# Router logits in two banks, gate sums on another engine, and earlier requests for the first expert's weights

**Trace summary.** One profiled execution on the slowest core, in us unless ns is written; L12 is line 12 of the kernel. 1 busy time (PEld: TensorE's weight loads), 2 busy tenths in 40 slices (PEclk: granted clock), 3 DMA queues, 4 the chain that ended last, 5 costly groups with the idle time before them and its releaser, 6 DMA issues.

```text
span 2057.3 us, 39422 instructions
## 1 busy us (share of the span) xinstructions
PE 1983.8 (96%) x15010; PEld 1852.7 (90%) x15010; DVE 778.3 (38%) x1950; ACT 660.3 (32%) x1124; POOL 202.2 (10%) x210
## 2 busy tenths in 40 slices
PE   6999999998699999999999999999999999999997
PEld 5677788877689999999999999999999999999997
DVE  4343467423455445554455442222222222221114
ACT  4222345323155444554555441111111111111113
POOL 0000000001111111111111111111111111110010
PEclk9999989999799999999999999999999999999999
DMA  5223834132799899988999898878888877777765
GB/s 189 74 77 130 266 87 108 54 103 93 275 366 325 296 321 331 330 305 315 322 333 321 297 327 298 288 278 285 288 279 288 269 249 263 254 251 249 267 233 194
DMA packets 241867, 507.96 MB, mean 247 GB/s; under 512 B 13703, under 2 KB 14343, under 8 KB 241792
## 3 DMA queue, kind: packets, MB, share of 16 engines
q1 hardware_dynamic: 224704, 457.91, 63.3%
q0 software_dynamic: 16000, 47.31, 8.1%
q10 hardware_dynamic: 1120, 2.16, 0.3%
HBM read 469.55 MB, written 46.33 MB: 251 GB/s over the span
## 4 chain that ended last, share of the span: by engine, by line
PE 77%; DMA 1%; DVE 1%; issue 1%; ACT 1%; SPq 0%; POOL 0%; DVEq 0%; ACTq 0%; POOLq 0%
PE ps L1834 45%; PE ps L1843 12%; PE ps L1884 3%; PE ps L1882 3%; PE ps L1883 3%; PE ps L1816 3%; PE ps L1725 2%; PE ps L1912 1%; PE ps L1727 1%; PE ps L1726 1%; DMA weights<-in_w_down 1%; PE ps L1749 1%; PE ps L1804 1%; PE ps L1737 0%; PE ps L1888 0%
## 5 line engine op out<-in xcount | busy, mean ns | idle before, releaser
L1834 PE MATMUL ps<-xg,weights 128*128 128x128 f32 (+3 forms) x8192 | 975.5, 281 | 0.7 <-DVE xg L1154 0.7
L1834 PEld LDWEIGHTS ps<-xg,weights 128*128 128x128 f32 x8192 | 968.0, 191 | 2.7 <-issue 1.1
L1843 PE MATMUL ps<-hidden,weights 128*128 128x136 f32 (+2 forms) x2048 | 271.8, 286 | 0.0
L1843 PEld LDWEIGHTS ps<-hidden,weights 128*128 128x128 f32 x2048 | 258.7, 190 | 0.0
L1624 DVE TENSOR_SCALAR glu<-ps,b_up_t 128x128 f32<-128x128 f32 (+3 forms) x256 | 74.1, 352 | 480.3 <-PE ps L1834 480.3
L1348 ACT ACTIVATE glu_sigmoid<-glu 128x512 f32<-128x512 f32 (+3 forms) x64 | 42.1, 658 | 491.8 <-DVE glu L1624 491.8
L1264 POOL DMA_INDIRECT acc_d<-y_rows,row_index_now x62 | 92.4, 1490 | 923.9 <-ACT y_rows L1390 417.2
L1610 DVE TENSOR_TENSOR w_down_rest<-weights,w_down_rest 128x1024 fp32r<-128x1024 f32 x128 | 148.1, 1219 | 32.2 <-ACT w_down_rest L1333 32.2
L1339 ACT ACTIVATE weights_r<-weights 128x1024 fp32r<-128x1024 f32 x128 | 129.5, 1050 | 11.0 <-DVE w_down_rest L1610 7.5
L1333 ACT ACTIVATE w_down_rest<-weights 128x1024 fp32r<-128x1024 f32 x128 | 124.2, 1041 | 12.6 <-DMA weights<-in_w_down 12.6
L1629 DVE TENSOR_SCALAR lin<-ps,b_up_t 128x128 f32<-128x128 f32 (+3 forms) x256 | 74.1, 352 | 113.5 <-PE ps L1834 111.9
(11 more groups left out here) (258 smaller groups left out, 2094.4 us busy)
## 6 DMA issues: line engine op xcount, KB each, us to landing
weights<-in_w_up SPq DMA_DIRECT2D x128, 2048.0 KB, 8.8
weights<-in_w_down SPq DMA_DIRECT2D x64, 2048.0 KB, 9.8
weights<-in_w_in SPq DMA_DIRECT2D x3, 2048.0 KB, 9.4
xt<-in_x SPq DMA_DIRECT2D x8, 512.0 KB, 4.4
qk_d<-stage_rounded SPq DMA_DIRECT2D x16, 256.0 KB, 2.5
qk_d<-stage_rest SPq DMA_DIRECT2D x16, 256.0 KB, 2.8
q_stack<-qk_d SPq DMA_DIRECT2D x16, 256.0 KB
k_stack<-qk_d SPq DMA_DIRECT2D x16, 256.0 KB
```

Of the source, the lines that this page charges most:

```text
L1834: last = pe.matmul(o, raw[c][:, k, t * P:(t + 1) * P], xg[:, k, 0:w], start=(k == 0), stop=(k == KT - 1))
L1843: last = pe.matmul(o, raw[c][:, k, t * P:(t + 1) * P], hid[:, k, 0:w], start=(k == 0), stop=(k == KT - 1))
```

**Timings so far.**

| what | before |
|---|---|
| median of three runs | 2060.66 us |
| profiled execution | 2058.92 us |
| its span | 2057.3 us |
| TensorE busy | 1983.8 us (96%) |
| VectorE busy | 778.3 us (38%) |
| ScalarE busy | 660.3 us (32%) |
| GpSimd busy | 202.2 us (10%) |
| data moved | 507.96 MB, mean 247 GB/s |

**Computes.**

```python
x = x + jnp.concatenate([y_pool, y_attn], axis=-1) @ w_out[l]
h2 = rms_norm(x, g_ffn[l])
logits = (hf @ w_router) + b_router            # 1024 x 32
top_vals, top_idx = lax.top_k(logits, TOP_K)   # 4 of 32
gates = jax.nn.softmax(top_vals, axis=-1)
...
a = xb @ w_up[e] + b_up[e]                     # rows of expert e, 1024 -> 2048
y = clamped_swiglu(a) @ w_down[e] + b_down[e]  # 1024 -> 1024
out = segment_sum(y * gate, token)
```

**Patch.** The logits of even and odd tiles go to two PSUM banks, and TensorE waits for the read-out of two tiles back. ScalarE does the last tile's squares after its last transposed copy, and VectorE handles the logits of the last tile but one ahead of the last reciprocal root. The gate sums and the scaling go from VectorE to ScalarE in eight operations each, and VectorE keeps the reciprocal, now in the middle of the item table. SyncE no longer waits for the first gather between the first chunk of the first item and the other five.

```diff
@@ -1168,14 +1168,13 @@
                             sp.dma_start(bdn[r * NE:(r + 1) * NE, :], b_down[0]).then_inc(s_dl, 16)
 
 
-                sp.wait_ge(s_gv, 5)
+                sp.wait_ge(s_ex, 3)
                 sp.dma_start(h2g_d.rearrange("(i p) r -> p i r", p=P)[:, :, D:ROW], gall[:]).then_inc(s_gs, 16)
                 sp.wait_ge(s_tb, 1)
                 e0 = sp.value_load(tab[0:1, 0:1], min_val=0, max_val=NE - 1)
                 for c in range(NCH):
                     if c == 1:
                         n_items = sp.value_load(nit[0:1, NCLS - 1:NCLS], min_val=NE, max_val=MAX_ITEMS)
-                        sp.wait_ge(s_rw[0], 16)
                     sp.dma_start(raw[c][:], item_chunk(e0, c)).then_inc(s_raw[c], 16)
                 with sp.Fori(0, n_items - 1) as i:
                     e = sp.value_load(tab[0:1, bass.ds(i + 1, 1)], min_val=0, max_val=NE - 1)
@@ -1309,11 +1308,21 @@
                         h2_t(i - 1, 1)
                         h2_rows(i - 1)
                     h2_t(i, 0)
-                    root(i)
+                    if i < NT - 1:
+                        root(i)
                 h2_t(NT - 1, 1)
+                root(NT - 1)
                 h2_rows(NT - 1)
                 act.wait_ge(s_gl, 1)
                 act.activation(ex[:], ex[:], ACT.Exp).then_inc(s_ex, 1)
+                act.wait_ge(s_gv, 1)
+                for i in range(NT):
+                    last = act.activation(gall[:, i, :], ex[:, i, :], ACT.Copy, accum_out=gsum[:, i, 0:1])
+                last.then_inc(s_ex, 1)
+                act.wait_ge(s_gv, 2)
+                for i in range(NT):
+                    last = act.activation(gall[:, i, :], ex[:, i, :], ACT.Copy, scale=gsum[:, i, 1:2])
+                last.then_inc(s_ex, 1)
                 act.wait_ge(s_b0, 1)
                 act.wait_ge(s_dl, 48)
                 act.wait_ge(s_og, 2 * NT)
@@ -1463,7 +1472,7 @@
                     n = RV * i
                     dve.wait_ge(s_rl, i + 1)
                     dve.wait_ge(s_xi, i + 1)
-                    dve.scalar_tensor_tensor(out=lg[:, i, :], in0=psum[6][:, 0:NE], scalar=rst2[:, i:i + 1], in1=brr[:],
+                    dve.scalar_tensor_tensor(out=lg[:, i, :], in0=psum[6 + i % 2][:, 0:NE], scalar=rst2[:, i:i + 1], in1=brr[:],
                                              op0=ALU.mult, op1=ALU.add).then_inc(s_rv, 1)
                     dve.wait_ge(s_rv, n + 1)
                     dve.max(top8[:, i, :], lg[:, i, :]).then_inc(s_rv, 1)
@@ -1487,9 +1496,11 @@
                     if i < NT:
                         residual(i, 0)
                         scaled(i, 0)
+                    if i == NT:
+                        choose(NT - 2)
                     if i >= 1:
                         rstd(i - 1)
-                    if i >= 2:
+                    if 2 <= i < NT:
                         choose(i - 2)
                     if i < NT:
                         residual(i, 1)
@@ -1526,6 +1537,8 @@
                 done(dve.tensor_tensor(ina[:], items.unsqueeze(1).to_broadcast([NE, NCLS, ITEMS]), per_item(st[:]), ALU.is_ge))
                 done(dve.tensor_tensor(inb[:], items.unsqueeze(1).to_broadcast([NE, NCLS, ITEMS]), per_item(en[:]), ALU.is_ge))
                 done(dve.tensor_tensor(ina[:], ina[:], inb[:], ALU.subtract))
+                dve.wait_ge(s_ex, 2)
+                dve.reciprocal(gsum[:, :, 1:2], gsum[:, :, 0:1]).then_inc(s_gv, 1)
                 done(dve.tensor_reduce(tsum[:], ina[:].rearrange("e c i -> e i c"), AX.X, ALU.add))
                 dve.scalar_tensor_tensor(out=row2[:, 1, :], in0=items, scalar=st[:, NCLS - 1:NCLS], in1=ina[:, NCLS - 1, :],
                                          op0=ALU.subtract, op1=ALU.mult)
@@ -1540,14 +1553,6 @@
                 done(dve.tensor_copy(nit[:, 0:NCLS], cb[:]))
                 assert step[0] == N_ROW
 
-
-
-                dve.wait_ge(s_gv, 1)
-                dve.tensor_reduce(gsum[:, :, 0:1].rearrange("p i a -> p (i a)"), ex[:], AX.X, ALU.add).then_inc(s_gv, 1)
-                dve.wait_ge(s_gv, 2)
-                dve.reciprocal(gsum[:, :, 1:2], gsum[:, :, 0:1]).then_inc(s_gv, 1)
-                dve.wait_ge(s_gv, 3)
-                dve.tensor_tensor(gall[:], ex[:], gsum[:, :, 1:2].to_broadcast([P, NT, NE]), ALU.mult).then_inc(s_gv, 2)
 
 
                 mk = msk[:].rearrange("p i e -> p (i e)")
@@ -1742,11 +1747,11 @@
                     if k == 0:
                         if i == 0:
                             pe.wait_ge(s_mc, 64)
-                        else:
-                            pe.wait_ge(s_rv, RV * (i - 1) + 1)
+                        elif i >= 2:
+                            pe.wait_ge(s_rv, RV * (i - 2) + 1)
                     if k % 4 == 0:
                         pe.wait_ge(s_te, 2 * i + k // 4 + 1)
-                    last = pe.matmul(psum[6][:, 0:NE], h2t[i % 2][:, k, :], wr[:, k, :], start=(k == 0), stop=(k == KT - 1))
+                    last = pe.matmul(psum[6 + i % 2][:, 0:NE], h2t[i % 2][:, k, :], wr[:, k, :], start=(k == 0), stop=(k == KT - 1))
                     if k == KT - 1:
                         last.then_inc(s_rl, 1)
```

**Predicted.** TensorE, working 96% of the span, was taken to bound the kernel. The terms -6.5 - 1.3 + 0 - 5.8 + 1.7 = -11.9 us gave 2049 us, range 2039 to 2058.

**Effect.** New time over old: 0.993, so faster.

The changed kernel takes 2039.55 us (median of 8 runs, 2036.43 to 2047.3). Measured again beside it, the kernel before takes 2053.32 us (8 runs, 2050.19 to 2061.16). The ratio is 0.993, with a 95% interval of 0.9917 to 0.9942: faster by 0.6 to 0.8%, or 12 to 17 us. The profiled execution took 2038.46 us, its span is 2036.8 us.

The account below looks back on a forecast made before the run.

Parts of the forecast that it names:

- The gates: Gate sums moved to ScalarE: 3 us of sums, some 0.7 us showing at the item table, cancelling what VectorE sheds; about 0.
- The router's six waits: TensorE's six waits for the logits read-out inside the output projection should vanish with two banks: 6.5 us gained.
- Behind the last tile: Last router wait: 1.3 us expected back, since the final transposes still wait for VectorE and ScalarE.
- The first item: Weights asked for earlier: the 4.1 us stand in the down products and 1.7 us of lower clock go, 5.8 us.
- the first gathered rows: First gather runs against the weights: 1.7 us on top of the 6.8 us TensorE waits for it.
- The feared 25 us: Strongest opposing case: the first gather queues behind 12 MB of weights some 25 us, eating every gain; 2071 us, held unlikely.

**Why the prediction was partly wrong.**

The prediction named the right main parts and the right direction, and put the gain at 11.9 us and the time at 2049 us. Measured were about 14 us (0.7% of 2053 us) and 2039.55 us, at the very edge of its range. The main cause of the gain is the second logits bank: with one bank put back into the changed kernel it took 2049.25 us instead of 2039.55, and a tile of the output projection took 14.94 us instead of 13.57. The step that failed is the price of TensorE's waits: they were counted at their idle time, 6.5 us at the router, and 8.0 us were gained there. The gates, put at nothing, are a second such step.

- **The router's six waits: 6.5 us were said, 8.0 measured.** This is the term of the sum that was mis-sized most. The prediction added up TensorE's idle time, 1.04 to 1.11 us for each wait. But from the first tile's router product to the seventh's the kernel before took 89.43 us (410.92 to 500.35) and the changed one 81.44 us (405.95 to 487.39). Products overlap in a stream (0.39 us long in the profile, 0.23 us apart), and a wait also costs that overlap: at one of them, 1.29 us went between the neighbouring products where the profile calls 1.04 idle.
- **Behind the last tile: 1.3 us were said, 1.8 measured** (6.85 to 5.03 us from the last half tile's residual add to the read-out of its logits). With the two banks alone in the kernel before it was 2.1 us, so the new order of the last tile's work brought nothing beyond the banks.
- **The gates: 0 was said, 0.85 us gained.** What failed here is the size of ScalarE's sums: 3 us were estimated and VectorE was to wait 0.7 us for them. The eight sums took 1.8 us (503.32 to 505.13); in the trace the read of the accumulator overlaps the next sum, which begins 0.21 us after the one before it. VectorE didn't wait, and the two operations of 0.42 us each that it shed count in full: from the last logits to the item table it is 10.57 us before and 9.72 after. The gates were never moved alone; the three profiled kernels with the sums on ScalarE all take 9.7 us there and the three others 10.6.
- **The first item: 5.8 us were said, 6.8 to 7.5 measured; the first gathered rows came 2.1 to 2.7 us later, where 1.7 were said.** TensorE's stop in the down products and the slow stretch behind it went, as forecast. With the wait for the gather put back alone, TensorE stood 4.1 us again and its granted clock was 0.51 behind that: three steps took 4.94 us in place of 2.73, so the slow stretch costs 2.2 us and not 1.7. The net worth is 4.7 us there and 4.8 us in the kernel before with that wait alone removed; the prediction's net was 4.1. One execution of each kernel stands behind these figures, and the same stretches differ by up to 1.7 us between kernels that ask for the weights at the same point.
- **The gather: it doesn't queue behind the weights.** The feared 25 us didn't come (by the prediction's own terms that case comes to 2072 us, not 2071). TensorE could start on the rows 7.7 us after the gather was asked for, within what gathers under load took before (8.6 us at most), and ahead of weights that had been asked for 3 us before it.
- **The level from which the sum started.** The prediction subtracted from 2060.66 us, a median of three runs. Eight runs of the same kernel gave 2053.32 us and 31 runs 2054.03 us. This is the larger part of the miss in the time, 7.3 of the 9.5 us between 2049 and 2039.55; the mis-sized terms make up the rest.

What each part is worth between the same events of the two profiled executions: 8.0 (six waits) + 1.8 (last tile) + 0.85 (gates) + 4.8 (early weights, net) = 15.5 us, inside the measured gain of 12 to 17 us. The two profiled executions differ by 20.5 us. The 5.0 us more lie ahead of what the change touches: 3.9 us are an earlier start of the output projection, and 1.1 us lie in its first products, where the granted clock was 0.50 in the kernel before (390.2 to 395.2 us) and 0.71 in the changed one (386.3 to 391.3 us).

**What to carry to other kernels.**

On the engine that sets the end, count a wait by the distance between the same two instructions with and without it, not by its idle time alone: here 1.04 us of idle time cost 1.29 us between the neighbouring products, and the six tiles got 1.33 us shorter each. When a difference of half a per cent is to be forecast, cut the span at events that both kernels have, and subtract from a level that more than three runs bear: here the start of the output projection, ahead of all that the change touches, moved by 9.4 us between six profiled executions, while the last 1467 us repeated to 0.1 us. A prefetch that had been held back behind a small urgent transfer may be let go if the traces show that such transfers get through under full load; its price here was 2.1 to 2.7 us for a gain of 7.

**What the runs showed that was not expected.**

Most of the scatter between the profiled executions sits in one place. In the six of them, one of each kernel here, the output projection starts between 385.5 and 394.9 us, with the same instructions ahead of it. Three of them have a wait of TensorE in the attention stage that the others lack or have in small; this is the kernel with the early weights alone, 200 to 385 us (waits, then a window of 20 us with its busy times, granted clock, DMA share and GB/s):

```profile
PE ps L892 <- DMA k_rest_and_neg_c<-negc_d: 4.4, 1, 4.4
...
260.00:280.00 20.00, 15.68 (x65) 13.69 (x65) 7.19 (x18) 5.43 (x12) 0.00 (x0) 0.56 0.42 96
```

and the changed kernel, which has no such wait, over the same window:

```profile
260.00:280.00 20.00, 19.07 (x157) 17.45 (x157) 14.99 (x35) 11.71 (x26) 0.93 (x2) 1.00 0.45 110
```

The wait was 4.2 us before, 3.9 us with the wait for the gather put back, 4.4 us here, 1.7 us with one bank again, and absent in the other two; the starts were 390.2, 388.1, 394.9, 385.5, 386.3 and 386.4 us. So the late starts go with a late landing of that transfer and with a lower granted clock behind it (a mean of 0.56 here, where 0.50 is the level of 1.2 GHz and 1.00 that of 2.4). They don't explain all of it: with nearly the same wait, the output projection starts almost 5 us later here than in the kernel before the change. That one causes the other was not tried.
